# Products of constants on TensorE in the waits of a two-layer decoder trunk

## The diff under test

Two helpers issue products of ident_b (a bfloat16 identity, 128 x 128) with neg_ssd (bfloat16, broadcast to 512 columns) into a PSUM bank that the next real group overwrites, or into PV[3]. They are called at eleven places. In the mixing layer the helper first waits for the bank to be free.

```diff
--- before.py
+++ after.py
@@ -433,6 +433,14 @@
 
                 pe.wait_ge(*a_free(L, na[0]))
 
+            def keep_running(n):
+
+                if nv[0] >= 4:
+                    pe.wait_ge(*v_free(L, nv[0] - 3))
+                for _ in range(n):
+                    pe.matmul(PV[nv[0] % 4 if nv[0] >= 4 else 3][:, :], ident_b[:, :],
+                              neg_ssd[:, :].unsqueeze(1).to_broadcast([P, 4, P]), start=True, stop=True)
+
             def arrived(item):
                 at = ORDER.index(item)
                 s = at % WSLOTS
@@ -540,8 +548,12 @@
                                       [(v(s, h), pT[:, s, h, :]) for s in range(tiles)])
                 last.then_inc(*a_full.up())
 
+            if L == 0:
+                pe.wait_ge(const_ready, 3)
+            keep_running(6 if L == 0 else 14)
             for tt in range(NT):
                 normed_transposes(0, tt)
+            keep_running(2)
             a_taken()
             pe.wait_ge(*v_free(L, nv[0]))
 
@@ -591,6 +603,7 @@
             for tt in range(NT):
                 u_item(5, tt)
             z_half(0)
+            keep_running(10)
 
             pe.wait_ge(*xc_ready(L, 4))
             for tt in range(NT):
@@ -730,6 +743,7 @@
             wq = k_tiles(arrived(15), D_ATT)
             wo = [W[:, 14 % WSLOTS, KT * 256:KT * 256 + D_MODEL], W[:, 15 % WSLOTS, KT * 256:KT * 256 + D_MODEL]]
             normed_transposes(1, 0)
+            keep_running(5)
             a_taken()
             queries(0)
             q_group = na[0]
@@ -747,6 +761,7 @@
             mem_logits(0)
             pe.wait_ge(*a_free(L, qt_group))
             mem_logits(1)
+            keep_running(16)
             pe.wait_ge(*p_ready(L, NT + 1))
             p_transposes(0, 2)
             a_taken()
@@ -763,8 +778,10 @@
             project(1)
             released[14] = released[15] = v_full, nv[0]
 
-            for tt in range(NT):
-                normed_transposes(2, tt)
+            normed_transposes(2, 0)
+            keep_running(9)
+            normed_transposes(2, 1)
+            keep_running(2)
             a_taken()
 
             pe.wait_ge(*v_free(L, nv[0]))
@@ -809,10 +826,17 @@
                                  skip_group_check=True)
             last.then_inc(slot_free[slot_of(t)], 1)
 
+        def keep_on(pe, n):
+
+            for _ in range(n):
+                pe.matmul(PV[3][:, :], ident_b[:, :], neg_ssd[:, :].unsqueeze(1).to_broadcast([P, 4, P]),
+                          start=True, stop=True)
+
         def pe_dense(pe, L):
 
 
             g = first_block(L)
+            keep_on(pe, 7)
             sums = [b[:, :] for b in (PA[2], PA[3], PV[0], PV[1])]
             high, low = ([lambda i, t=t, a=a: a[:, t % 2, (i // 2) * P:(i // 2 + 1) * P] for t in range(FT)]
                          for a in (ahd, ald))
@@ -840,6 +864,7 @@
                                      wr[:, k, :], start=(k == 0), stop=(k == KT - 1))
             last.then_inc(*router_full.up())
 
+            keep_on(pe, 5)
             pe.wait_ge(*mask_ready(M, 1))
             for at, pairs in ((0, [(tri_s, 0)]), (8, [(tri_s, 1), (ones, 0)]), (16, [(ones, 0), (ones, 1)])):
                 for i, (m, tt) in enumerate(pairs):
@@ -879,6 +904,7 @@
             gather(0)
             pe.wait_ge(*table_ready(M, 1))
             slot_info(0)
+            keep_on(pe, 8)
             more = pe.value_load(tabi[0:1, 0:1], min_val=1, max_val=MAX_OVER + 1)
             with pe.Fori(0, N_EXP - 1 + more) as b:
                 g = first_block(L) + b
```

## The program it belongs to

```python
for i in range(DEPTH):                                   # DEPTH = 2
    h = rms_norm(x, mix_norm_g[i]);  u = h @ w_in[i]     # one projection for all head groups
    y_conv = conformer_conv(...)                         # 256 channels, width 31
    y_ssd  = ssd_mixer(...)                              # 8 heads x 64, chunks of 128
    y_att  = dsa_attention(...)                          # indexer picks the keys, 4 heads x 64
    x = x + concat(y_conv, y_ssd, y_att) @ w_out[i]
    h = rms_norm(x, memx_norm_g[i]);  m = rms_norm(mem, mem_norm_g[i])
    x = x + memory_cross_attention(h, m, ...)            # 4 heads over 256 memory rows
    h = rms_norm(x, ffn_norm_g[i])
    x = x + (swiglu(h, ...) if i % 2 == 0 else moe_swiglu(h, ...))   # D_FF = 2816

def swiglu(h, wg, wu, wd):
    return (silu(h @ wg) * (h @ wu)) @ wd
# moe_swiglu: logits = h @ w_router; the two best of 8 experts per token, softmax over
# their logits, swiglu of each expert for its tokens, weighted sum
```

## Baseline

| | |
|---|---|
| median of three runs | 1471.53 us |
| the profiled execution | 1471.14 us, its span 1469.3 us |
| mean granted clock of TensorE | 0.976 |
| PE busy | 1379.6 us, 94% of the span |
| VectorE (DVE), ScalarE (ACT) busy | 70%, 58% |
| DMA | 377.41 MB, 257 GB/s |
| share of the chain that ended last | PE 88%, ACT 7%, DVE 2% |
| sync queue waiting for PE (L808 frees a weight slot), 675 us to the end | 697.5 us |

### Profiler output for the unedited kernel

One profiled execution on the slowest core, in us unless ns is written; L12 is line 12 of the kernel. 1 busy time (PEld: TensorE's weight loads), 2 busy tenths in 40 slices (PEclk: granted clock), 3 DMA queues, 4 the chain that ended last, 5 costly groups with the idle time before them and its releaser, 6 DMA issues.

```text
span 1469.3 us, 22914 instructions
## 1 busy us (share of the span) xinstructions
PE 1379.6 (94%) x8814; PEld 1179.1 (80%) x8814; DVE 1025.6 (70%) x1539; ACT 851.9 (58%) x1295; POOL 30.8 (2%) x68
## 2 busy tenths in 40 slices
PE   7998978999989989778999999999999999999996
PEld 5866657999978666568888889888888898888885
DVE  3975136445428862347888888888888888888886
ACT  3134155344331342426787777777777777777775
POOL 1000000000000000000000000000000000000000
PEclk9999989999999999969999999999999999999999
DMA  9542313544632523234998989989989899899893
GB/s 376 216 158 87 132 41 101 200 176 175 242 142 105 222 94 125 86 143 146 373 403 298 374 352 368 378 318 376 396 307 367 364 344 386 328 369 398 312 359 139
DMA packets 37421, 377.41 MB, mean 257 GB/s; under 512 B 4560, under 2 KB 4832, under 8 KB 7680
## 3 DMA queue, kind: packets, MB, share of 16 engines
q1 hardware_dynamic: 33696, 365.97, 64.1%
q0 software_dynamic: 2416, 8.54, 2.4%
q10 hardware_dynamic: 1264, 2.29, 0.5%
HBM read 371.53 MB, written 5.24 MB: 256 GB/s over the span
## 4 chain that ended last, share of the span: by engine, by line
PE 88%; ACT 7%; DVE 2%; issue 2%; DMA 1%; ACTq 0%; POOLq 0%; DVEq 0%; POOL 0%
PE PA L469 16%; PE PA L781 14%; PE PA L783 14%; PE PA L782 14%; PE PA L808 6%; PE PA L804 6%; PE PA L805 6%; PE PV L469 4%; ACT FB_R L1083 2%; ACT HT L1083 1%; PE PV L899 1%; PE PV L805 1%; PE PV L808 1%; PE PV L804 1%; PE PA L531 1%
## 5 line engine op out<-in xcount | busy, mean ns | idle before, releaser
L1485 DVE TENSOR_TENSOR W_R<-W,FB_R 128x2048 fp32r<-128x2048 f32 (+1 forms) x399 | 699.6, 1755 | 128.6 <-ACT FB_R L1083 128.0
L1083 ACT ACTIVATE FB_R<-W 128x2048 fp32r<-128x2048 f32 (+1 forms) x399 | 591.1, 1481 | 7.4 <-PE PV L808 7.4
L781 PE MATMUL PA<-FB_R,HT_R 128*96 128x256 f32 x1408 | 405.2, 288 | 2.9 <-DVE HT_R L1485 2.9
L783 PE MATMUL PA<-FB_R,HT_R 128*96 128x256 f32 x1408 | 395.3, 281 | 0.0
L782 PE MATMUL PA<-W_R,HT_R 128*96 128x256 f32 x1408 | 394.8, 280 | 0.0
L781 PEld LDWEIGHTS PA<-FB_R,HT_R 128*96 128x96 f32 x1408 | 228.7, 162 | 13.6 <-issue 3.0
L782 PEld LDWEIGHTS PA<-W_R,HT_R 128*96 128x96 f32 x1408 | 228.6, 162 | 10.6
L783 PEld LDWEIGHTS PA<-FB_R,HT_R 128*96 128x96 f32 x1408 | 228.1, 162 | 0.0
L804 PE MATMUL PA<-FB_R,U_R 128*96 128x512 f32 (+1 forms) x396 | 156.5, 395 | 8.1 <-ACT U_R L1083 8.1
L805 PE MATMUL PA<-W_R,U_R 128*96 128x512 f32 (+1 forms) x396 | 155.1, 392 | 0.0
L469 PE MATMUL PA<-W,HT 128*128 128x384 f32 (+3 forms) x576 | 146.1, 412 | 6.6 <-ACT HT L1083 5.2
(11 more groups left out here) (306 smaller groups left out, 1417.4 us busy)
## 6 DMA issues: line engine op xcount, KB each, us to landing
W<-wffn_dram SPq DMA_DIRECT2D x200, 1536.0 KB, 8.8
W<-wmix_dram SPq DMA_DIRECT2D x32, 1536.0 KB, 8.1
H<-mem_dram ACTq DMA_DIRECT2D x2, 1024.0 KB, 6.1
X<-x_dram SPq DMA_DIRECT2D x2, 512.0 KB, 4.4
normed_rows<-H POOLq DMA_DIRECT2D x1, 1024.0 KB, 10.4
out_dram<-X POOLq DMA_DIRECT2D x1, 1024.0 KB, 12.1
H<-normed_rows,next_tok POOLq DMA_INDIRECT x8, 11.4
out_dram<-Z,this_tok POOLq DMA_INDIRECT x8, 8.5
```

Source lines behind the costliest of these rows:

```text
L781: pe.matmul(dst, a_high, b_high, start=start, stop=False, skip_group_check=True)
L783: return pe.matmul(dst, a_low, b_high, start=False, stop=stop, skip_group_check=True)
L1083: return act.activation(dst, src, ACT.Copy, scale=scale)
L1485: return v.tensor_tensor(dst, whole, high, ALU.subtract)
```

## Forecast, written ahead of the run

TensorE was taken to set the end, holding 88% of the chain's span. Gains of 14.3 us plus 4.5 us at the router, less 1.3 us for overruns, gave 17.5 us: 1454 us predicted, between 1447 and 1464.

## Timing with the edit

Faster: a run takes 1.0% less time than it did.

The kernel with the change takes 1456.29 us (median of 4 runs, 1454.55 to 1460.91), against 1471.3 us before (4 runs): ratio 0.990, 95% interval 0.9871 to 0.993. It is 15.0 us faster. Times are medians; the ratio and its interval are worked out over all runs, so they can differ in the last digits from the quotient of two medians.

What follows compares the result with a forecast made beforehand.

Steps and rivals of the forecast that it cites:

- twelve disturbed windows: Windows of 12 us each with the clock below full: about 65 us at half clock, PE working in some 47 us.
- The memory attentions: Products in the wait of each memory attention, 16 taking 3.7 us of 4.46 us: about 3 us gained in each.
- The dense layer and the start of layer 1: Products in the waits there: 2 us gained ahead of the dense layer, 2.6 us at the start of layer 1.
- The router region: Worth up to 9 us; 4.5 us taken, as the router's 8-column products may let the clock fall again.
- the rest of the expert loop: Expert loop: should just shift, as its loads wait for PE and not PE for them.
- The SSD stretches: Added products at each SSD stretch: 1.6 us gained at each.
- The start: Added products at the start of the kernel: half a microsecond gained.
- Overruns: Products that overrun their wait: 1.3 us taken off the gain; nearly all were expected to fit.
- The seven ahead of the dense layer: Seven added products ahead of the dense layer: the tightest fit in their wait.
- The strongest way to the other side: Clock falls despite the products, each taking 0.46 us; overruns of 1 to 3 us at about ten places, some 1485 us.

## Afterwards

### Why the prediction was right, and which steps missed

The main cause is the granted clock of TensorE. In the kernel before, PE worked at half clock (1.2 GHz) after most of its longer waits (0.50 from 204 to 212 us, behind the 4.46 us wait of the memory attention). The change puts constant products of 512 columns into the waits, and with them the clock stayed at full (2.4 GHz) in nine of the twelve disturbed windows of 12 us. The work behind the waits, which lies on the path to the end, ran up to 1.8 times as fast: eight transposes took 1.09 us for 1.97. The mean clock went from 0.976 to 0.992, the time from 1471.3 to 1456.3 us. With four times as many products of 8 columns in the same waits the clock fell as before, and the kernel took 1471.97 us beside 1474.51 us for the kernel before. So the mere presence of instructions in the waits is not the cause; whether the width counts or the longer time that wide products fill (3.63 us for 1.76 in that wait) is not told apart. 1454 us were forecast. That the sum came this close is in part luck: by the profiles some steps of the forecast were too high by 7.0 us together and others too low by 2.9 us.

**The memory attentions: right.** About 3 us each were forecast. The stretch from the transposes of the probabilities to the next norm went from 16.6 to 13.2 us in both layers, and with these 16 products alone the kernel took 1467.35 us beside 1474.51 us, 7.2 us less and nearly half of the whole gain.

**The dense layer and the start of layer 1: right.** 2 us and 2.6 us were forecast; the two traces differ by 2.01 us and 2.38 us.

**The router region: right in kind, a little low in size.** 4.5 us were forecast, from up to 9, as the clock might fall again at the 8-column products of the router. It did fall as they ended, from 1.00 at 636 us to 0.50 at 640 us, and so it did in the three other profiles of kernels with these fillings; that the eight columns are the reason is not shown. Still 2.85 us came from the router to the first expert product and 2.34 us in the first microseconds of the expert layer, 5.2 us in all. The router's 32 products ran nearly all at full clock (6.97 us became 3.77), and the gather's 32 products mostly at half (5.56 us became 5.83). As forecast, the rest of the expert loop just shifted: 793.8 us before and 793.9 after.

**The SSD stretches: the step that failed.** The forecast took 1.6 us per layer because transposes on PE's chain ran at half clock there. The chain of waits of before has PE and one ScalarE eviction in that stretch, and not DVE, which stands close behind (start, length, what):

```profile
113.63 1.40 PE PV L599 x8
115.03 1.71 PE PV L605 x8
116.73 0.87 PE PA L451 x4
...
117.62 1.15 ACT qkT L1083 x2
...
118.82 1.68 PE PV L522 x16
120.50 3.75 PE PA L469 x11
```

After the change the chain goes through DVE:

```profile
115.21 0.67 PE PV L612 x4
...
118.39 2.27 DVE FB L1710 x2
...
120.68 0.17 DVE m L1713
...
120.89 1.13 PE PV L530 x4
122.01 2.13 PE PA L477 x6
```

The clock stayed at full, the second eight transposes became shorter (1.91 us to 1.06), and PE then waited for DVE: on the chain the next projection began 6.80 us after the first transpose, for 6.87 before. From the SSD transposes to the memory queries layer 0 took 74.78 us before and 74.73 after. Without these ten products, one profile had PE at half clock there in layer 0 and at full clock in layer 1: 74.81 and 74.73 us. So at full clock only the four first transposes and the four products behind DVE's mark, 1.8 us in all, are PE's share of the way to the projection; DVE's steps set the rest. In one profile of the change a fall at 530 us cost 1.6 us in layer 1; in another of the same kernel it was not there.

**The start: the second step that failed.** A gain of half a microsecond was forecast for six products ahead of the first transposes; none came. The first projection product still began at 13.4 us (13.5 before), and it waited for ScalarE's eight evictions, which the trace shows released by a load (rows) that lands at 11.2 us. So the earlier transposes gained nothing. In the profile PE then stood for 3.06 us, the clock fell at about 14.8 us, and the first 64 projection products took 15.8 us for 14.1. The kernel without the six products had 14.1 us there, yet took the same time within its interval (1458.5 us, and 1457.5 for the change beside it). So whether they cost time stays open.

**Overruns: smaller than forecast.** 1.3 us were taken off; the five products ahead of the expert mask are the only ones that ran over their wait visibly, by some 0.3 us, as they ran at half clock. The seven ahead of the dense layer, called the tightest, left PE no idle time, and the stretch up to that layer still took 7.48 us for 7.49.

From the forecast sum of 17.5 us to the 13.3 us between the two profiled spans: -4.7 us at the SSD stretches (3.2 us forecast, 1.5 us lost), -2.1 us at the start, -0.2 us in layer 1, +0.9 us in the memory attentions, +0.7 us in the router region, and +1.3 us for overruns, whose cost already lies in the stretches measured; that gives 13.4 us. The strongest way to the other side, in which the clock falls in spite of the products and they run over their waits, was seen at single places only.

The Trainium skill, TensorE: Matmul & The Clock Gate, Back-to-back issue gap, gives for products taken by themselves 512 / 2.4 + 2.5 = 216 ns from one product of 512 columns to the next at full clock and 512 / 1.2 = 427 ns at half. The traces agree: fourteen added products take 3.20 us, which is (3.20 - 0.38) / 13 = 0.217 us from one start to the next, 0.38 us being the duration of one, and the five ahead of the mask, at half clock, take 2.15 us on the chain, 0.43 us each. For a stream in which each product has its weight load the same section of the Trainium skill states about 131 ns; the added products have a load each (108 loads for 108 products of the first helper) and were never that close, so here the measured 0.217 us decides.

### What to carry to other kernels

Filling most of a wait of PE with wide products of constants pays where PE's own work behind the wait is on the path to the end and ran at half clock before. Count that work alone, and look for the engine that stands close behind PE in the stretch: shortening PE there only turns into a wait for it. Size each filling to end shortly before the awaited data at full clock (3.6 of 4.5 us here), and look afterwards at each stretch's granted clock, as it can fall although PE is busy (the router here).

### What the runs showed of the hardware that was not expected

The granted clock of the first microseconds is not to be read from the records. The change's first six products stand in a window with granted clock 1.00 and take 2.72 us, and two such products at the same pace take 1.06 us (at 11.06 us in the kernel without the six), so that they follow each other at (2.72 - 1.06) / 4 = 0.42 us, near twice the 0.217 us of full clock; the eight transposes at 7.5 us took 1.94 us before, as those at 0.50 do later (1.97 us). In the kernel with the memory products alone the granted clock reads 1.00 from 14 to 16 us as well, while PE did 6 projection products there and the kernel before did 11.

A busy PE is not a PE at full clock. Before, the router's 32 products of 8 columns ran back to back for 6.97 us with the clock at 0.50 throughout; after, they began at full clock, and it fell between 638 and 640 us, as they ended. The columns are the window, its length, the busy time of PE, weight loads, DVE, ScalarE and GpSimd, then granted clock, DMA share and GB/s:

```profile
636.00:638.00 2.00, 2.00 (x19) 2.00 (x20) 2.00 (x1) 0.00 (x0) 0.00 (x0) 1.00 1.07 313
638.00:640.00 2.00, 2.00 (x17) 1.73 (x17) 0.26 (x3) 0.00 (x0) 0.00 (x0) 0.86 0.87 248
640.00:642.00 2.00, 2.00 (x8) 0.99 (x6) 1.52 (x14) 0.31 (x2) 0.00 (x0) 0.50 0.99 408
```

These windows are of the first profile of the change. PE is busy for all of each, and the clock falls. What makes it fall there is not shown.

The place of a fall moves from run to run of one kernel. The SSD stretch of layer 1 took 76.38 us in one profile of the change and 74.73 in another, 1.6 us for one fall, and four runs of the change spread over 6.4 us (1454.55 to 1460.91) with mean clocks from 0.991 to 0.994. The Trainium skill, TensorE: Matmul & The Clock Gate, What's actually happening, says that the number of products that a kernel runs at half clock at its start differs from run to run of one kernel. The two profiles of the change agree: the first sixteen transposes took 1.26 and 1.09 us per eight in one, and 1.91 and 1.59 us in the other.
